# Moving small VectorE and ScalarE work between the weight splits of a fused decoder kernel, and the split attention output to other SBUF

### What does this kernel compute?

```python
def first_block(x, p, ...):
    u = rmsnorm(h, g_mix_pre[i])
    proj = u @ w_in[i]
    qa, ka, va, qb, kb, vb, gla, glb = jnp.split(proj, splits, axis=-1)
    ya = dilated_mixture_attention(heads_a(qa), heads_a(ka), heads_a(va)) @ w_branch_a[i]
    yb = stick_breaking_attention(heads_b(qb), heads_b(kb), heads_b(vb)) @ w_branch_b[i]
    gate_a = jax.nn.sigmoid(gla.astype(jnp.float32)).astype(h.dtype)
    gate_b = jax.nn.sigmoid(glb.astype(jnp.float32)).astype(h.dtype)
    mix = (gate_a * ya + gate_b * yb) @ w_out[i]
    h = h + rmsnorm(mix, g_mix_post[i])
...
def second_block(x, c, ctx, ...):
    for layer in range(DEPTH_2):            # layer 0: pool and convolution, layer 1: hgrn2
        h = rms_norm(x, pre_g[layer]) * (1.0 + scale) + shift
        hc = rms_norm(ctx, pre_g[layer]) * (1.0 + scale_c) + shift_c
        ...
        # layer 1: q and g from h alone; v and the two forget gates from h and hc
        zf_l, zb_l, i_l, q_l, g_l = jnp.split(h_lat @ w_in, idx, axis=-1)
        zf_c, zb_c, i_c = jnp.split(h_ctx @ w_in[:, :idx[2]], idx[:2], axis=-1)
        ...
        x = x + gate * rms_norm(y, post_g[layer])
        if not last:
            ctx = ctx + gate_c * rms_norm(yc, post_g[layer])
```

### What does the change do?

Six things change. The halves YA go from the place of the keys (F + 44 and F + 60 KB) to that of the split input U (F), so they can be written only once the last gate group is multiplied; on ScalarE they come behind that group's eviction. In attention A, one `yield` of VectorE moves from behind the normalization of the probabilities to before it. In the branch projections VectorE multiplies branch A by its gate only behind the splits of branch B. In the last layer the two context residuals that stood in `q0` go into `rest()`, whose pieces are cut at n = 2 and 5 on both engines, and `X1c.begin(3)` is dropped there, so that the scaled context rows are first made behind the last split of `g0`.

```diff
-        YAh, YAl = (self.sb(n, [128, 4, T], F32R, F + kb) for n, kb in (("YAh", 44), ("YAl", 60)))
+        YAh, YAl = self.halves("YA", 4, T, F)
@@ def scalar
         G = P.chunks(f"gate{g}")
-        if g == 7:
-            P.finish()
-            P.late(m.YA, cut(m.qa), lambda k: [(S("aa_y"), 8)]).upto(3)
         P.plain(G, lambda b, g=g: m.gt[:, b, 512 * g:512 * g + 512], 1.0)
-    P.late(m.YB, cut(m.qb), lambda k: [(S("ab_y"), 4)]).upto(3)
+    P.finish()
+    YA = P.late(m.YA, cut(m.qa), lambda k: [(S("aa_y"), 8), (S("mm"), G.done)])
+    YB = P.late(m.YB, cut(m.qb), lambda k: [(S("ab_y"), 4)])
+    YA.upto(3)
+    YB.upto(3)
@@ def scalar, rest
             P.again(m.nh, "fc", m.CX2, m.ji, n)
-            if n in (1, 4):
+            if n % 3 == 2:
                 yield
@@ Vector.attention_a
             yield
+            yield
             e.wait_ge(S("aa_e"), n + 1)
             e.reciprocal(st[:, 3:4], st[:, 2:3]).then_inc(S("aa_i"), 1)
             e.wait_ge(S("aa_i"), n + 1)
             e.tensor_scalar(Sx[:, :, 0:nk], Sx[:, :, 0:nk], st[:, 3:4], None, ALU.mult).then_inc(S("aa_p"), 1)
-            yield
             yield
             yield
@@ def vector
+    e.wait_ge(S("mm"), G.done)
     P.late(m.YA, cut(m.qa)).upto(3)
-    e.wait_ge(S("mm"), G.done)
     P.late(m.YB, cut(m.qb)).upto(3)
@@ def vector, branch projections
         G = P.chunks(f"ba{g}")
+        if g:
+            mix(g - 1)
+        G2 = P.chunks(f"bb{g}")
         e.wait_ge(S("mm"), G.done)
         e.wait_ge(S("gt_sig"), 2 * g + 2)
@@
         t.then_inc(S(f"set{G.s}"), 1)
-        if g:
-            mix(g - 1)
-        G2 = P.chunks(f"bb{g}")
         e.wait_ge(S("mm"), G2.done)
@@ def vector, rest
-        for n in range(2, 8):
+        e.wait_ge(S("ld_cx"), 32)
+        for n in range(8):
             P.residual("fc", m.Y0[:, 2:4, :], m.CX2, m.nf.rs[:, 2:4], n)
-            if n in (4, 7):
+            if n % 3 == 2:
                 yield
         P.total(m.nh)
         P.invert(m.nh)
-        X1c.begin(3)
         yield
@@ def vector, q0
         if j == 0:
-            e.wait_ge(S("ld_cx"), 32)
-            for n in range(2):
-                P.residual("fc", m.Y0[:, 2:4, :], m.CX2, m.nf.rs[:, 2:4], n)
             P.ada_turn(2)
```

### What does the profiler show before the change?

How to read it: one execution, slowest core, us unless ns; L and a number is a source line. 1 busy time by engine, 2 the same in 40 slices (tenths; PEclk the granted TensorE clock), 3 DMA queues, 4 the chain that set the end, 5 groups by cost and what they waited for, 6 DMA issues and landing times.

```text
span 3324.0 us, 44464 instructions
## 1 busy us (share of the span) xinstructions
PE 3254.6 (98%) x18722; PEld 2717.3 (82%) x18722; DVE 1583.7 (48%) x2097; ACT 1435.2 (43%) x2032; POOL 34.9 (1%) x30
## 2 busy tenths in 40 slices
PE   8999999999999999999999999999899999999998
PEld 7988888688888877777787878788788988889886
DVE  5444556566666654456322222342644455444554
ACT  5444545455555544356222121232544444444453
POOL 0000003000000000000000000000000000000000
PEclk9999999999999999999999999999999999999999
DMA  6665556766767777765455544543423333233343
GB/s 211 180 194 182 161 161 199 241 216 226 237 227 231 237 246 239 237 210 187 147 173 168 171 149 162 165 143 99 143 87 102 96 105 111 91 107 96 107 135 120
DMA packets 394086, 556.66 MB, mean 167 GB/s; under 512 B 16880, under 2 KB 239088, under 8 KB 392736
## 3 DMA queue, kind: packets, MB, share of 16 engines
q1 hardware_dynamic: 391360, 540.08, 50.7%
q0 software_dynamic: 2240, 13.04, 1.0%
q10 hardware_dynamic: 288, 0.70, 0.1%
HBM read 551.53 MB, written 2.23 MB: 167 GB/s over the span
## 4 chain that ended last, share of the span: by engine, by line
PE 95%; DVE 2%; ACT 1%; DMA 1%; issue 1%; SPq 0%; DVEq 0%; ACTq 0%
PE ps L707 87%; PE ps L732 3%; PE ps L920 1%; PE ps L773 1%; PE ps L938 1%; PE ps L942 1%; DVE wlo L1676 1%; PE ps L904 0%; PE ps L880 0%; DMA CX<-in_ctx 0%; ACT whi L1125 0%; PE ps L924 0%; PE ps L833 0%; DMA raw<-in_ada_w 0%; DMA H<-in_x 0%
## 5 line engine op out<-in xcount | busy, mean ns | idle before, releaser
L1676 DVE TENSOR_TENSOR wlo<-raw,whi 128x1024 fp32r<-128x1024 f32 x819 | 1003.8, 1228 | 1301.5 <-ACT whi L1125 1299.3
L1125 ACT ACTIVATE whi<-raw 128x1024 fp32r<-128x1024 f32 x824 | 866.3, 1058 | 1235.7 <-PE ps L707 1063.4
L707 PE MATMUL ps<-HCh,whi 128*128 128x512 f32 (+1 forms) x1664 | 608.1, 365 | 0.0
L707 PE MATMUL ps<-HCl,whi 128*128 128x512 f32 (+1 forms) x1664 | 595.7, 358 | 0.0
L707 PE MATMUL ps<-HCh,wlo 128*128 128x512 f32 (+1 forms) x1664 | 595.7, 358 | 0.0
L707 PE MATMUL ps<-V,whi 128*128 128x512 f32 x1408 | 499.4, 399 | 0.0
L707 PE MATMUL ps<-V,wlo 128*128 128x256 f32 x1408 | 393.6, 280 | 0.0
L707 PE MATMUL ps<-whi,HCh 128*128 128x256 f32 (+1 forms) x1152 | 375.9, 326 | 1.5 <-DVE HCl L1790 1.5
L707 PEld LDWEIGHTS ps<-HCh,whi 128*128 128x128 f32 x1664 | 316.3, 190 | 73.3 <-issue 29.5
L707 PE MATMUL ps<-wlo,HCh 128*128 128x256 f32 (+1 forms) x1152 | 367.3, 319 | 0.0
L707 PE MATMUL ps<-whi,HCl 128*128 128x256 f32 (+1 forms) x1152 | 367.1, 319 | 0.0
(11 more groups left out here) (310 smaller groups left out, 3828.6 us busy)
## 6 DMA issues: line engine op xcount, KB each, us to landing
raw<-in_ada_w SPq DMA_DIRECT2D x192, 512.0 KB, 4.5
raw<-in_w_up SPq DMA_DIRECT2D x176, 512.0 KB, 4.6
raw<-in_w_in SPq DMA_DIRECT2D x160, 512.0 KB, 3.9
raw<-in_od_w_in SPq DMA_DIRECT2D x160, 512.0 KB, 3.5
raw<-in_ev_w_in SPq DMA_DIRECT2D x96, 512.0 KB, 5.8
raw<-in_w_down SPq DMA_DIRECT2D x88, 512.0 KB, 4.6
raw<-in_w_out SPq DMA_DIRECT2D x32, 512.0 KB, 4.3
raw<-in_w_ple_gate SPq DMA_DIRECT2D x32, 512.0 KB, 4.3
```

The costliest lines, as they stand in the source:

```text
L707: mm = e.matmul(to, a, b, start=first and t == 0, stop=last, skip_group_check=True)
L1125: e.activation(m.whi[ch.i % SPLIT][:, 0:n], m.raw[ch.slot][:, 0:n], ACT.Copy).then_inc(S("hi"), 1)
L1676: e.tensor_tensor(m.wlo[ch.i % SPLIT][:, 0:n], m.raw[ch.slot][:, 0:n], m.whi[ch.i % SPLIT][:, 0:n].bitcast(F32), ALU.subtract).then_inc(S( ...
```

### How long did it take before?

| what | value |
|---|---|
| median of 3 runs | 3322.42 us (3319.58 to 3325.81) |
| the profiled execution's own time | 3325.81 us |
| its span | 3324.0 us |
| PE busy | 3254.6 us (98%) |
| DVE busy | 1583.7 us (48%) |
| ACT busy | 1435.2 us (43%) |
| PE in the chain that ended last | 95% |
| PE busy in 300 to 520 us (attention) | 214.17 of 220 us |
| PE waited for Sx L1863 (normalized probabilities) | 3.9 us in 3 waits |
| PE waited for YAl L1790 (low half of branch A's input) | 1.4 us in 1 wait |
| PE waited for hnf L1739 (scaled rows before a transpose) | 5.7 us in 2 waits |
| granted TensorE clock, mean | 0.992 |

### What was predicted before the run?

TensorE was taken to bound every touched stage, waiting almost only for operands made late. Terms 7 + 2.7 + 0.6 + 1.8 = 12 us, cut to 11 for absorption, gave 3333 us, range 3326 to 3340.

### Faster or slower?

New time over old: 1.0067, so slower.

| | before | after |
|---|---|---|
| median | 3321.16 us (4 runs, 3319.58 to 3325.81) | 3345.14 us (4 runs, 3343.35 to 3345.38) |
| ratio | | 1.0067, 95% interval 1.0055 to 1.0079 |
| span of the profiled execution | 3324.0 us | 3341.5 us |

The account below looks back on a forecast made before the run.

Parts of the forecast that it names:

- Attention: Attention head steps: probabilities normalized one split later, 0.6 to 1.4 us each in seven, nothing in one, together about 7 us.
- Branch projections: First gate product behind second branch's splits: 1.1 us in rounds 1 and 3, less in 0, none in 2, about 2.7.
- The halves of branch A: YA halves wait for the last gate group and its eviction: gap grows from 1.55 to about 2.1 us, so 0.6 us.
- Last layer: Queries to values: first scaled context block behind one more split (1.23 us), last square some 0.5 us later: about 1.8 us.
- Some of it is absorbed: Whole kernel: waits already there absorb some of the 12 us sum, so the forecast says 11 us.

### Why was the prediction right in direction and wrong in size?

The main cause of the 22 us: TensorE, busy 98% of the time before, was made to wait 19.5 us longer for small results of VectorE that the change put behind weight splits. The two large pieces are about equal. In the last layer one wait grew from 0.56 to 8.52 us, and the last layer's part alone measured 0.25% (8 us); in attention the waits for the normalized probabilities grew from 3.9 us (three) to 11.6 us (seven), and the moved yield alone measured 0.28% (9 us). The branch order added 3.1 us of waits (0.12%, 4 us), the moved halves 0.7 us (0.05%, not clear of nothing).

**Attention: right.** The prediction said that the normalized probabilities come one split later and that seven of eight head steps then hold TensorE, together about 7 us. The waits grew by 7.7 us, in seven head steps by 0.8 to 1.6 us each, and the step with 1.9 us of slack had none. It worked because each step's slack was read from the row of the normalization and that of the transposes.

**Branch projections: right, but for round 0.** The first gate product comes behind one more split, and TensorE waits for its PSUM banks. Foreseen were 1.1 us in rounds 1 and 3, less in round 0, nothing in round 2, 2.7 us together. Measured with this order alone: 1.04, 1.04 and 1.00 us in rounds 0, 1 and 3, none in round 2, together 3.1 us. Round 0 waited as long as the others.

**The halves of branch A: right in size, with something hidden in it.** They can be written only behind the last gate group and its eviction. Foreseen was a gap wider by 0.6 us; the wait grew from 1.39 to 2.10 us. Against the end of the last gate group ScalarE starts the high halves 2.7 us later than before, so 0.7 us is little. Before, the first low half took 2.47 us beside a GpSimd split that ran from 503.30 to 505.67, and the other three some 0.41 us each; after, behind such a split, all four took 1.43 us. The later place escaped this, of which the prediction said nothing. The Trainium skill (SBUF — State Buffer, Who interferes with whom) says that a VectorE instruction with two SBUF inputs contends with a GpSimd instruction that reads SBUF, as its second input comes through a shared read interface; both traces agree (2.47 us beside the GpSimd split, 0.41 us without).

**Last layer: the step that failed.** The prediction took the scaled context rows to come later by one split (1.23 us) and half a microsecond for the last square, and called it 1.8 us. TensorE's wait for them grew by 8.0 us. What it left out is the other engine. Before, two residuals were made ahead, in `q0`, and ScalarE's cuts lay at n = 1 and 4 while VectorE's lay at 4 and 7, so ScalarE always squared residuals of the step before and had the next chunk rounded in time. With equal cuts at 2 and 5 each engine in each step needs what the other makes in that same step: round (1.05 us), split (1.23), first residual, three squares, round. A step took 4.95 us where it had taken 3.13, with both engines idle in turn. Putting ScalarE one step later, with VectorE's order untouched, cut the wait from 8.50 to 3.88 us: 4.6 us are this alternation. The other 3.3 us (3.88 less 0.56) are VectorE's order, which was seen but sized too small: besides the split (1.2 us) two residuals, which take 1.4 us, now stand behind the third split, and VectorE then waits 0.8 us for the last square. With the alternation left in and the early start of the scaled rows kept, the wait was 6.41 us, 2.1 us shorter. These divisions of the wait rest on single traces; the medians of these runs (3328.06, 3325.39 and 3325.22 us) agree in direction and are too close together to give the sizes.

**"Some of it is absorbed": not shown.** The prediction took 1 us off its sum of 12 for waits that were there already. The four parts, timed one by one, add to 0.70%, and the whole is 0.67%; the difference is 1 us, and the intervals are some 3 us wide on each side. So nothing can be said for or against this step, which is 1 us of the miss. Of the 11 us by which the rise exceeded the 11 us forecast, 6.2 are the wait in the last layer (8.0 against 1.8), 1.2 the other three waits together, and the 2 to 3 us left are those of the next paragraphs.

**The clock.** The prediction had no term for it. In the whole change TensorE's granted clock was 0.50 (1.2 GHz) for 4.3 us behind the long wait:

```profile
2410.40:2416.20 5.80, 0.02 (x1) 0.50 0.35 103
2416.20:2420.50 4.30, 4.30 (x21) 0.50 0.36 122
```

The clock stood at half from 2410.4 us, 2.7 us after TensorE had run dry, until 2420.5 us, so about 2.1 us went to slow matmuls. All four traces that have the last layer's new cuts (the whole change, and three runs of that layer's part with waits of 8.50, 6.41 and 3.88 us) have such a stretch behind the wait, and none of the four without them has. Part of it comes back: the next stretch at half clock in that layer is 6.8 us long in the trace of before and 3.4 us in that of after, which is 1.7 us. The Trainium skill (TensorE: Matmul & The Clock Gate, What's actually happening) says that the gate has two states, 1.2 and 2.4 GHz; the windows read here, 0.50 and 1.00 away from the changes, agree. The same section of the Trainium skill says that the number of matmuls at the low clock differs between runs of one kernel; the wait of 2.10 us for the halves of branch A, followed by half clock in one program and by full clock in another, fits it.

Over the whole kernel, added up from windows of 0.5 us, TensorE was busy at half clock for some 38 us before and 35 us after, and for 26 to 36 us in the six other traces. So between these two traces the clock adds nothing. The rise of 22 us is 2 to 3 us more than the 19.5 us of waits; the trace of before is that of its slowest run and the one with most time at half clock, so a usual run of before may lose less to it than one of after. That is not shown, and the rest stays open, as it lies inside the interval (18 to 26 us).

### What carries over to other kernels?

When small work is spread between large pieces on two engines, look at what each engine takes from the other within one step: if both take something made in the same step, the steps run in series; here a skew of one step took 4.6 us off a wait of 8.5 us, more than the order inside VectorE was worth (3.3 us). Price a moved instruction by the slack between its end and the instruction that takes it, row by row; where TensorE is busy 98% of the time, count on no slack elsewhere to pay it back: here the parts timed alone add to 0.70% and the whole measured 0.67%. Work that stands in front of a stage and looks like it is merely early (here two residuals of 1.41 us) may be what keeps the engines a step apart.

### What did the runs show of the hardware?

Waits of equal length (2.10 us) ahead of the same matmuls were followed by half clock for 3.4 us in one program and by full clock in another, and a wait of about 2.04 us in attention, the same code in six of the traces, was followed by half clock in three of them and by full clock in three. So one trace does not tell whether a wait of this length brings such a stretch. Behind the wait of 3.88 to 8.52 us in the last layer half clock stood in four traces of four. The four 128x256 low halves took 1.43 us together without a GpSimd split beside them; with one beside it, the first of them alone took 2.47 us. A 128x1024 split on VectorE took 1.23 us, and 2.77 us where it started 0.71 us behind one on GpSimd.
